# Sixteen early gate tiles of four weights, half of them staged in the halo's turned tokens

### What is the reference?

```python
h = rmsnorm(x)
proj = einsum('bsd,dn->bsn', h, w_in)                  # N_IN = 10240 columns
a_u, a_v, a_gate, b_qkv, b_gate, g_a, g_b = split(proj)
ya = (spatial_gating(a_u, a_v) * silu(a_gate)) @ w_oa
yb = (dilated_mixture(b_qkv) * silu(b_gate)) @ w_ob     # 8 heads, 3 patterns (128,1) (512,4) (2048,16)
merged = sigmoid(g_a) * ya + sigmoid(g_b) * yb
out = x + merged @ w_out
```

### What does the change do?

Sixteen gate tiles, of four weights, are computed early in place of eight tiles of two weights. The first two gate weights are loaded after x chunks 1 and 3, the others after 6 and 9; the weights of the first attention step, which were loaded after chunks 3, 7 and 12, are loaded after 7, 12 and 16. The first eight tiles are staged in the accumulator as before; the second eight are staged in the part of `hTh` that belongs to halo chunks 0 to 7, and the copies of those chunks wait for their stores. The per-kind shifts and the spare banks of the scheduler have other values, and the shift of the norm sums and of the products with v within a step is smaller by one in the later steps.

```diff
@@ -35,9 +35,13 @@
 STEPS = ((0, 0), (0, 1), (1, 0), (1, 1), (0, 2), (1, 2)) + tuple((hp, p) for hp in (2, 3) for p in range(3))
 STEP_OF = {step: s for s, step in enumerate(STEPS)}
 N_GATES = 32
-N_EARLY = 8
-EARLY_PACE = (8, 11)
-EARLY = (((0, 0), (1, 0)), ((0, 1), (1, 1)), ((0, 2), (1, 2)), ((0, 3), (1, 3)))
+N_EARLY, IN_ACC = 16, 8
+EARLY_PACE = (1, 3, 6, 9)
+EARLY_SLOT = (6, 7, 1, 3)
+EARLY = (((0, 0), (1, 0), (2, 0)),
+         ((0, 1), (1, 1), (2, 1), (3, 0), (3, 1)),
+         ((0, 2), (1, 2), (2, 2), (3, 2)),
+         ((0, 3), (1, 3), (2, 3), (3, 3)))
 
 
 def ssl(start, n, step):
@@ -149,7 +153,7 @@
         self.op("rd", "P", 1.1, 0.05, (("rms", n + 1),))
         self.op("hb", "V", 1.32, 0.1, (("rd", n + 1), ("tp", n + 1 - NHB), ("gc", 1)), slot=slot)
         tp = self.op("tp", "T", 0.5, 0.2, (("hb", n + 1), ("ci", 1)), take=1, spare=1)
-        self.op("hT", "V", 0.72, 1.15, (("tp", n + 1),), src=tp, gives=True, t0=ci, halo=halo)
+        self.op("hT", "V", 0.72, 1.15, (("tp", n + 1), ("gs", N_EARLY if halo and ci < 8 else 0)), src=tp, gives=True, t0=ci, halo=halo)
         (self.halo_at if halo else self.own_at)[ci] = n + 1
 
     def chunks_in(self, halo, t0, t1):
@@ -236,7 +240,7 @@
         elif hp >= 2:
             ready.append(("yb", 4 * (hp - 1)))
         elif hp == 0:
-            ready.append(("gs", N_EARLY))
+            ready.append(("gs", IN_ACC))
         self.op("ac", "V", 1.16 if p else 0.71, lag + 0.1, ready, src=pv, gives=True, **where)
         self.pairs_of_step[s] = m + 1
         for g in groups:
@@ -297,7 +301,7 @@
         for p, block in EARLY[g]:
             if p not in self.fill_w:
                 self.n_dense += 1
-                self.fill_w[p] = self.load("ld", "w_in", COL_GB + p * 128, 6 + self.n_dense % 2, late=0, pace=EARLY_PACE[p])
+                self.fill_w[p] = self.load("ld", "w_in", COL_GB + p * 128, EARLY_SLOT[p], late=0, pace=EARLY_PACE[p])
             self.gate(p, block)
 
     def gate(self, p, g):
@@ -446,11 +450,11 @@
 PATIENCE = 0
 
 
-LATE = {"a1": 1.8, "ac": -1.8, "bg": 8.4, "bn": -6.4, "ev0": -3.2, "ev1": 6.9, "ex": -3.8, "ez": 5.6,
-        "fl": -9.9, "fw": 1, "gea": -6.7, "gev": 1.5, "gp": 3.9, "hT": -0.6, "mk": 1.4, "norm": 8.1,
-        "pv": -0.2, "qn": -1.1, "rs": -0.2, "sc": -1.1, "sp": -1.5, "sq": -3.6, "ss": -2.3, "tp": -5.1,
-        "v": 2.4, "vc": -0.9, "vg": 1, "yb": -1.7}
-SPARE = {"a1": 0, "bg": 2, "fo": 0, "gp": 1, "qk": 0, "sc": 1, "sp": 2, "tp": 1, "ug": 0, "v": 0}
+LATE = {"a1": 4.8, "ac": -1, "bg": 8.6, "bn": -7.3, "ev0": -2.8, "ev1": 1.1, "ex": -0.7, "ez": 11.8,
+        "fl": -12.5, "fw": 4.9, "gea": -12.7, "gev": 16.2, "gp": 3.9, "hT": -6.5, "mk": 5.3, "norm": 9.2,
+        "pv": -0.2, "qn": -1.3, "rs": 3.4, "sc": -1.1, "sp": 4.7, "sq": -3.6, "ss": -0.8, "tp": -4.5,
+        "v": 2.2, "vc": -1.6, "vg": 3.7, "yb": -4.9}
+SPARE = {"a1": 0, "bg": 1, "fo": 0, "gp": 1, "qk": 0, "sc": 1, "sp": 2, "tp": 2, "ug": 2, "v": 0}
 TABLE = {"rs": "exp", "ex": "exp", "ez": "exp", "fl": "exp", "vg": "gelu", "gu": "gelu", "th": "gelu"}
 ON_POOL = ("ln", "gm", "mt", "rd", "va")
 LINK = {"x": 1.45, "gs": 0.9, "ci": 0.4, "cb": 0.9, "cm": 1.7, "wv": 6.5, "wo": 6.5}
@@ -477,7 +481,7 @@
 
     own = [lambda ci=ci: o.chunk(ci, False) for ci in range(NCH)]
     halo = [lambda ci=ci: o.chunk(ci, True) for ci in range(NCH)]
-    o.weights_of(0, late=4, pace=(3, 7, 12))
+    o.weights_of(0, late=4, pace=(7, 12, 16))
     q, rest = o.step(0, 2, 4)
     for g in range(4):
         for task in own[4 * g:4 * g + 4]:
@@ -485,17 +489,17 @@
         q[g]()
         o.early_fills(g)
     halo[15]()
-    o.weights_of(1, pace=(16, 16, 17))
+    o.weights_of(1, pace=(15, 19, 17))
     run(q[4:], 2, (halo[14], halo[13], halo[12]))
     now = rest
     late_halo = [halo[ci] for ci in range(11, -1, -1)]
     ends = []
-    o.credit = 1
+    o.credit = 2
     for n in range(N_STEPS):
         o.weights_of(n + 2)
         after = []
         if n + 1 < N_STEPS:
-            nq, after = o.step(n + 1, 2, 3)
+            nq, after = o.step(n + 1, 1, 3)
             mixed = []
             for i in range(max(len(nq), len(now))):
                 if i < len(now):
@@ -629,7 +633,7 @@
         self.w_in = [self.semaphore(f"w_in{i}") for i in range(NW + 1)]
         self.x_in = [self.semaphore(f"x_in{i}") for i in range(NXO)]
         self.xf_in = [self.semaphore(f"xf_in{i}") for i in range(NOT)]
-        self.g_early = self.semaphore("g_early")
+        self.g_early = [self.semaphore(f"g_early{i}") for i in range(2)]
         self.g_out = [self.semaphore(f"g_out{i}") for i in range(NGS)]
         self.g_back = [self.semaphore(f"g_back{i}") for i in range(NGL)]
         self.stored = [self.semaphore(f"stored{i}") for i in range(NOT)]
@@ -672,7 +676,9 @@
         acc_b, off = m.at("acc1", [128, 2, T], F32, off)
         a0 = off
         acc_a, off = m.at("acc", [128, 2, T], F32, a0)
-        self.early, _ = m.ring("early", N_EARLY, [128, 512], F32, a0)
+        in_acc, _ = m.ring("early", IN_ACC, [128, 512], F32, a0)
+        in_halo = [m.at(f"early_h{k}", [128, 512], F32, base + 4096 * k)[0] for k in range(N_EARLY - IN_ACC)]
+        self.early = in_acc + in_halo
         ty0 = off
         self.ty, off = m.ring("ty", NTY, [128, 512], F32, off)
         self.gs, off = m.ring("gs", NGS, [128, 512], F32, off)
@@ -740,7 +746,7 @@
     def gate_place(self, k):
 
         if k < N_EARLY:
-            return self.early[k], self.g_early, 0
+            return self.early[k], self.g_early[k // IN_ACC], 0
         r = k - N_EARLY
         return self.gs[r % NGS], self.g_out[r % NGS], 16 * (r // NGS)
 
@@ -770,7 +776,8 @@
             elif kind == "gl":
                 for n in range(NGS):
                     q.wait_ge(self.g_out[n], 16 * len(range(n, N_GATES - N_EARLY, NGS)))
-                q.wait_ge(self.g_early, 16 * N_EARLY)
+                for sent in self.g_early:
+                    q.wait_ge(sent, 16 * IN_ACC)
                 q.wait_ge(S["vp_mm"], 32)
                 if i >= NGL:
                     q.wait_ge(S["mm_ok"], i + 1 - NGL)
@@ -1141,6 +1148,8 @@
                                         ALU.mult, ALU.mult).then_inc(S["hb_ok"], 1)
             elif kind == "hT":
                 q.wait_ge(S["tp_mm"], i + 1)
+                if one.halo and one.t0 < 8:
+                    q.wait_ge(self.g_early[1], 16 * (N_EARLY - IN_ACC))
                 tv = ps[:].bitcast(BF16).rearrange("p (k t) -> p k t", k=8)
                 dst = self.hTh if one.halo else self.hTo
                 ve.tensor_copy(dst[:, :, one.t0 * 128:(one.t0 + 1) * 128], tv).then_inc(S["hT_ok"], 1)
@@ -1183,7 +1192,7 @@
                     if one.hp >= 2:
                         q.wait_ge(S["yb_ok"], 4 * (one.hp - 1))
                     if one.hp == 0:
-                        q.wait_ge(self.g_early, 16 * N_EARLY)
+                        q.wait_ge(self.g_early[0], 16 * IN_ACC)
                     if one.hp == 1:
                         q.wait_ge(S["hb_ok"], o.own_at[NCH - 1])
                     ve.tensor_copy(av, ov).then_inc(S["acc_ok"], 1)
```

### What does the profiler show before the change?

How to read it: one execution, slowest core, us unless ns; L and a number is a source line. 1 busy time by engine, 2 the same in 40 slices (tenths; PEclk the granted TensorE clock), 3 DMA queues, 4 the chain that set the end, 5 groups by cost and what they waited for, 6 DMA issues and landing times.

```text
span 944.4 us, 20538 instructions; the slowest of 8 cores (939.1 to 944.4 us)
## 1 busy us (share of the span) xinstructions
PE 905.7 (96%) x7160; PEld 522.4 (55%) x7264; DVE 634.7 (67%) x924; ACT 505.5 (54%) x875; POOL 180.7 (19%) x240
## 2 busy tenths in 40 slices
PE   2799999999999999999999999999999999999998
PEld 1445666656666666566756684454444444444443
DVE  4667878766665878875779887898778633333343
ACT  4568876666665757766577846854333322222100
POOL 5631211000000000000001000114444434333200
PEclk9899999999999999999999999999999999999999
DMA  9897531311212122211102722011212396532297
GB/s 252 209 224 193 130 95 35 60 43 35 46 24 58 23 55 38 47 25 34 24 13 32 105 48 33 1 44 25 45 26 38 61 203 119 118 85 67 81 303 263
DMA packets 34324, 79.34 MB, mean 84 GB/s; under 512 B 3888, under 2 KB 5040, under 8 KB 34224
## 3 DMA queue, kind: packets, MB, share of 16 engines
q0 software_dynamic: 15216, 26.61, 19.2%
q1 hardware_dynamic: 16560, 43.00, 14.3%
q10 hardware_dynamic: 2448, 8.40, 3.3%
HBM read 87.83 MB, written 16.78 MB: 111 GB/s over the span
## 4 chain that ended last, share of the span: by engine, by line
PE 91%; DMA 4%; issue 2%; DVE 1%; POOL 1%; ACT 1%; SPq 0%; POOLq 0%; DVEq 0%; ACTq 0%
PE pb L907 21%; PE pb L1014 15%; PE pb L925 13%; PE pb L1000 12%; PE pb L961 9%; PE pb L1022 6%; PE pb L981 5%; PE pb L952 5%; PE pb L937 3%; PE pb L913 2%; DMA xt<-xh 2%; DMA xt<-xo 1%; DMA wr<-w_in 1%; PE pb L898 1%; PE pb L991 1%
## 5 line engine op out<-in xcount | busy, mean ns | idle before, releaser
L907 PE MATMUL pb<-hTo,wr 128*128 128x512 bf16 x733 | 177.7, 382 | 5.8 <-issue 1.9
L1065 ACT ACTIVATE E<-pb 128x512 bf16<-128x512 f32 x192 | 102.6, 596 | 30.1 <-PE pb L937 29.5
L819 POOL DMA_DIRECT2D wr<-w_in x68 | 37.6, 554 | 411.2 <-PE pb L907 225.8
L907 PEld LDWEIGHTS pb<-hTo,wr 128*128 128x128 bf16 x768 | 71.4, 98 | 80.6 <-issue 4.0
L1000 PE MATMUL pb<-hTo,wr 128*128 128x512 bf16 x501 | 110.3, 379 | 0.6
L925 PE MATMUL pb<-wr,hTo 128*128 128x128 bf16 x1536 | 107.4, 222 | 0.0
L1050 ACT ACTIVATE sq<-pb 128x512 bf16<-128x512 f32 (+1 forms) x120 | 70.3, 586 | 61.6 <-PE pb L907 60.9
L925 PEld LDWEIGHTS pb<-wr,hTo 128*128 128x128 bf16 x1536 | 97.5, 120 | 4.4
L1057 ACT ACTIVATE lr<-pb,cf 128x512 f32<-128x512 f32 (+1 forms) x120 | 81.0, 675 | 32.2 <-PE pb L913 16.5
L1000 PEld LDWEIGHTS pb<-hTo,wr 128*128 128x128 bf16 x512 | 49.9, 98 | 59.5
L1173 DVE TENSOR_TENSOR E<-E,cbf 128x512 bf16<-128x512 bf16 x192 | 72.3, 422 | 13.7 <-ACT E L1065 12.7
(11 more groups left out here) (88 smaller groups left out, 1353.8 us busy)
## 6 DMA issues: line engine op xcount, KB each, us to landing
wr<-w_in POOLq DMA_DIRECT2D x68, 256.0 KB, 4.7
xt<-xo SPq DMA_DIRECT2D x16, 512.0 KB, 8.8
xt<-xh SPq DMA_DIRECT2D x16, 512.0 KB, 5.0
gl<-gates SPq DMA_DIRECT2D x32, 256.0 KB, 3.6
xf<-xo ACTq DMA_DIRECT2D x16, 512.0 KB, 5.8
out<-ot SPq DMA_DIRECT2D x16, 512.0 KB, 5.4
gates<-gs SPq DMA_DIRECT2D x24, 256.0 KB, 2.2
gates<-early SPq DMA_DIRECT2D x8, 256.0 KB, 15.0
```

Source lines behind the costliest of these rows:

```text
L907: ins = tn.matmul(ps[:, 0:one.n], w[:, kc, :], src[:, kc, one.t0:one.t0 + one.n], start=(kc == 0), stop=(kc == 7))
L1065: sc.activation(self.E[i % NE][:, h].rearrange("p b c q -> p (b c q)"), self.bank[one.src.banks[h][1]][:], AF.Exp, scale=8.0).then_inc(S[" ...
```

### How fast was the old version?

| what | value |
|---|---|
| median of 3 runs | 944.74 us (944.69 to 946.33) |
| the profiled execution | 945.44 us, span of its slowest core 944.4 us |
| TensorE (PE) busy | 905.7 us, 96% |
| VectorE (DVE) busy | 634.7 us, 67% |
| ScalarE (ACT) busy | 505.5 us, 54% |
| chain that ended last | PE 91%, DMA 4%, issue 2% |
| early gate tiles, issue of the store to landing | 15.0 us median of 8 |
| spans of the 8 cores | 939.1 to 944.4 us |

### Faster or slower?

Change in run time: -1.0%.

The changed kernel takes 935.4 us (median), the kernel before 944.7 us: ratio 0.990, 95% interval 0.988 to 0.992, or 9.3 us less (by the ratio, 0.9897, it is 9.7 us). Run again on another chip it gave 0.991 (0.989 to 0.993). The profiled execution of the changed kernel took 935.36 us; its cores span 931.2 to 934.0 us.

The account below looks back on a forecast made before the run. TensorE was taken to bound the kernel nearly everywhere except the first 40 us, where it waits for x; gains from tiles, clock and gaps, less delay and later loss, summed to 4 to 5 us less: 940.5 us, range 936.0 to 946.0.

Parts of the forecast that it names:

- Where the change acts TensorE waits, and elsewhere it is full: First 40 us: TensorE waits 20.4 us for x chunks, about 10 us behind the first; it bounds nearly everywhere else.
- 1.5 to 2 tiles more are done by about 35 us, worth 3 to 3.5 us: Start, before about 35 us: gate tiles moved into TensorE's holes, at 1.75 us each, gain 3 to 3.5 us.
- Less is lost to the low clock, 1 to 2 us: First 40 us: a busier TensorE saves 1 to 2 us of the twice 1.65 us lost on two slow tiles.
- Two more weights ahead of the eighth chunk put the full stretch off by 1 to 2 us: Start, on a full DMA: two more weights, less one q weight moved behind, delay TensorE's full stretch 1 to 2 us.
- More tiles at hand close small gaps before 100 us, 1 us: Later, before 100 us: more tiles at hand close some small TensorE gaps, gaining 1 us.
- Gate tiles run out sooner, at most 1 us lost: Later in the kernel: fewer gate tiles remain to fill TensorE, charged at most 1 us.
- The new ranks and spare banks are a risk: All twelve attention steps: they are reordered and, with fewer gate tiles, each loses 0.5 us on VectorE or ScalarE.
- The second eight tiles, in the halo's place, cost nothing: Halo's tokens: the place is needed only long after the second half's stores have landed, so no cost.
- The strongest case on the other side: Attention steps each lose 0.5 us, eight more stores delay the halo 5 us: about 947.5 us; chance of slower 0.15.

Follow-up runs that it names:

- two weights first: Kernel before (eight early tiles of two weights) with the scheduler's new numbers and the new order of loads, gate weights behind chunks 1 and 3: ratio 0.999, 943.8 us.

### Why was the prediction right in direction and wrong in size?

The main cause of the measured 9.3 us (9.7 by the ratio) is that TensorE becomes full at 22 to 24 us instead of 33 to 35 us and stays so (on core 7 at 23.5 us, before at 32.9 us). With the scheduler's old numbers put back, and so by the early tiles and the loads without them, the kernel was 6.4 us faster than before. It takes both halves of the main edit, the gate weights loaded ahead of the q, k and v weights, and tiles of four weights rather than two. With sixteen tiles but the loads late the kernel took 0.13% more than before; with the loads early but eight tiles 0.10% less; with both 1.0% less. All three had the scheduler's new numbers (shifts, spare banks, first credit and lag, here called the ranks), which alone, on the kernel before, gave 0.28%.

Step by step:

- *Where the change acts TensorE waits, and elsewhere it is full.* Right. From 100 to 600 us the cores whose records are complete show no idle time, before or after (at most 0.03 us).
- *1.5 to 2 tiles more are done by about 35 us, worth 3 to 3.5 us.* The way was right, the count too low. By 35 us a core had done 4.8 tiles where it had done 1.4, 3.4 more. At 1.73 us a tile (the distance of two full-rate tiles) that is 5.9 us, about what shows as 3.8 us less idle time before 40 us, 1.9 us less lost to the clock and 0.3 us of an earlier start.
- *Less is lost to the low clock, 1 to 2 us.* Right, at the upper end. The granted clock fell to half on seven of eight cores between 30 and 41 us before and on none after, 1.9 us by the windows. But the prediction laid two slow tiles, of 3.56 us each, to that fall. The first of them, at 23 us, ran with a recorded clock of 1.00, and the changed kernel still has its like (3.62 us at 24.34 us on core 7): only the second could be saved. Within the one profiled execution of before, core 7, which had no fall, spanned 939.1 us and the other seven 942.7 us on average; 0.8 us of that is its earlier start.
- *Two more weights ahead of the eighth chunk put the full stretch off by 1 to 2 us.* Wrong. The full stretch was not put off but began ten microseconds sooner: three gate tiles, the first at half rate for 3.6 us and the others of 1.7 us, cover the time in which the next four chunks come, and seven tiles are at hand behind the eighth. The delay of the chunks was real (on core 7, counted from the first transpose, the fifth came after 12.9 us where it came after 10.3, behind a wait of 3.8 us), but it falls ahead of 24 us, and the 3.8 us of saved idle time are what is left with it included. No further charge was due.
- *More tiles at hand close small gaps before 100 us, 1 us.* The size was about right, by luck: idle time between 40 and 100 us fell from 1.1 to 0.4 us (to 0.8 us in a second execution). The tiles alone did not do it. With them and the old ranks it was 1.3 us, with the new ranks and no more tiles also 1.3 us, with two weights only 4.8 us.
- *Gate tiles run out sooner, at most 1 us lost.* Nothing was lost; full cores have no idle time there.
- *The new ranks and spare banks are a risk.* Wrong, and this is the largest miss. They stood in the prediction only as a way to lose time, with no term in the sum. The two runs that moved them alone put them at 2.6 us (gained on the kernel before) and about 3 us (lost when taken out of the changed kernel, which then took 938.3 us, inside the range that was forecast). With the early tiles, they give 0.9 us less idle time between 40 and 100 us, 0.3 us less before, and 1.2 us less busy time of PE (909.8 to 908.6 us on cores with complete records).
- *The second eight tiles, in the halo's place, cost nothing.* The trace bears this out, though no run moves them alone. On all eight cores the copies of halo chunks wait only for their transposes, never for a store. On core 3 the last of those eight stores is issued at 70.6 us and they take 9.1 us to land (median), and the ninth halo copy, the first that has to wait for them, begins at 121.8 us:

```profile
DVE hTh L1155 <- PE pb L905: 9.2, 9, 3.7
```

```profile
70.61 0.32 SPq L771 DMA_DIRECT2D gates<-early_h  x1
```

```profile
121.76 0.68 DVE L1155 COPY hTh<-pb 128x1024 bf16<-128x1024 bf16 x1
```

The forecast of 940.5 us took 4.2 us off; the mean span of the cores fell by 9.7 us. Of the 5.5 us between the two, 2 us are idle time before 40 us (1.7 us forecast, the tiles less the delay, and 3.8 us measured), 0.4 us the clock, and 2.9 us PE's shorter busy time, for which the sum had no term. The strongest case on the other side, a loss of 0.5 us in each attention step, did not come to pass.

What is only in part explained is this shorter busy time (911.5 to 908.6 us on the cores with complete records, after the clock's share). The ranks bring 1.7 us of it when they are added to the kernel before, and 1.2 us when they are added to the early tiles; the same ranks with sixteen tiles and late loads leave it at 911.5 us. So it hangs on the order that results, and not on one edit. The lines of core 7, which had no fall of the clock before or after, show where it lies, first before, then after; the first group is the q and k tiles, the second the gate tiles, the third the scores:

```profile
L907 PE MATMUL pb<-hTo,wr 128*128 128x512 bf16 x768 | 183.3, 382 | 3.1 <-DMA wr<-w_in 2.6 <-ACT E L1065 0.5
...
L961 PE MATMUL pb<-hTo,wr 128*128 128x512 bf16 x256 | 60.5, 379 | 0.9 <-DMA wr<-w_in 0.9
...
L937 PE MATMUL pb<-qT,kT 64*128 64x128 bf16 x768 | 36.9, 218 | 0.0
```

```profile
L914 PE MATMUL pb<-hTo,wr 128*128 128x512 bf16 x768 | 181.1, 379 | 0.0
...
L968 PE MATMUL pb<-hTo,wr 128*128 128x512 bf16 x256 | 61.9, 387 | 0.0
...
L944 PE MATMUL pb<-qT,kT 64*128 64x128 bf16 x768 | 35.7, 218 | 0.0
```

Most of the 2.2 us of the q and k tiles only changed its group: the first tile at half rate was a q tile and is a gate tile now, and the gate tiles take 1.4 us more. The two together give 0.8 us and the scores 1.2 us. The scores took 35.7 us also with the new ranks alone, but 36.4 us with the old ranks and the early tiles, so a part of theirs comes with either edit. Why they overlap more stays open.

On the clock the trace agrees with the Trainium skill, "TensorE: Matmul & The Clock Gate", section "What's actually happening", that it has two levels: every fall in the profiled executions is to 0.50. By the section "HAM oscillation — how this bites in real kernels" of the same page of the Trainium skill, matmuls that are short against the loads they wait for bring the low clock back. Here it fell in all the kernels that left gaps between 28 and 36 us or 40 and 56 us: on seven cores of the kernel before, on five with the new ranks alone, on six with sixteen tiles and late loads, on all eight with two weights first. The cores on which it did not fall, core 7 of the kernel before among them, had such gaps too. Between 20 and 100 us it fell on no core of the three profiled executions in which TensorE was full from about 25 us (the changed kernel twice, and once with the old ranks).

### What carries over to other kernels?

In a start that is bound by loads, order the loads by how much matmul work each makes possible with what has already landed, not by which work the schedule needs first; then see whether the work at hand lasts until the next group arrives. One half without the other gave nothing here (less than the scheduler's new numbers gave alone). And a list scheduler's constants that come with a structural change are an edit of their own: give them a term of either sign in the sum, and measure them alone.

### What did the runs show of the hardware that was not expected?

- In every profiled execution but the one with doubled transposes, the first matmuls after the initial wait ran at half rate (a tile of 2.8 to 3.6 us, against 1.9 us) while the granted clock in the records was 1.00. The clock column alone understates what a late start costs.
- More work in the gaps did not keep the clock up, but it saved some of the loss. With the transposes of chunks 1 to 8 doubled, the recorded clock fell between 20 and 26 us on six cores (on one of them again at 34 us) and at 33 to 35 us on two, where it had fallen between 30 and 35 us on seven. Seven cores had one large tile at half rate, where in the kernel before seven had two.
- On cores whose matmul records are not complete (7158 of 7264 in the changed kernel), PE seems idle for 1% of every long stretch (49.47 of 50 us), and on cores with complete records for none of it. Such idle time is no room.
